# Prompt attention: both value products of a query-block pair in one place, probabilities in one ring of 31 tiles

## The diff under test

A group is now the long and the short part of a pair of blocks (all four units), or one memory unit. The value products of both parts stand together, behind the transposes of the unit that follows the group, with one wait for the probabilities, one for the reciprocals, and two transposes of reciprocals, side by side. VectorE multiplies both blocks of the gates in one pair of instructions, one unit later than before, behind that unit's maxima. The transposed probabilities stand in one ring of 31 tiles in place of four times 8, and a copy into it waits for the group that last used its tiles. The waits of other stages for the last part count groups instead.

```diff
+RING = 31
...
-        probsT = keep("probsT", [P, 4, NT, P])
+        probsT = keep("probsT", [P, RING, P])
         probs = keep("probs", [P, 2, T])
-        rec2 = keep("rec2", [P, 2, P])
+        rec2 = keep("rec2", [P, 2, 2, P])
...
-                    act.wait_ge(o_done, len(PARTS))
+                    act.wait_ge(o_done, len(GROUPS))
...
-        LAST_HEAD_PART = max(g for g, w in enumerate(PARTS) if w.p is not None)
+        Together = namedtuple("Together", "parts first last")
+
+        def groups_of():
+
+            for i, w in enumerate(PARTS):
+                if w.p is None:
+                    yield Together((i,), w.first, w.second)
+                elif w.q < NT // 2:
+                    yield Together((i - 1, i), PARTS[i - 1].first, w.second)
+        GROUPS = list(groups_of())
+        GROUP_OF = [next(g for g, w in enumerate(GROUPS) if w.first <= n <= w.last) for n in range(len(UNITS))]
+        LAST_HEAD_GROUP = max(g for g, w in enumerate(GROUPS) if len(w.parts) == 2)
...
-        def part_done_at(n):
-
-            return PART_OF[n - 1] if n and PARTS[PART_OF[n - 1]].second == n - 1 else None
+        def group_behind(n, late):
+
+            return GROUP_OF[n - late] if n >= late and GROUPS[GROUP_OF[n - late]].last == n - late else None
...
+        TILE_AT, FILL_AFTER, ring, held = [], [], 0, [-1] * RING
+        for n, u in enumerate(UNITS):
+            tiles, last_use = [], []
+            for k0 in range(0, u.nk // P, 4):
+                width = min(4, u.nk // P - k0)
+                if ring + width > RING:
+                    ring = 0
+                last_use.append(max(held[ring:ring + width]))
+                for i in range(width):
+                    held[ring] = GROUP_OF[n]
+                    tiles.append(ring)
+                    ring += 1
+            TILE_AT.append(tiles)
+            FILL_AFTER.append(last_use)
+            assert all(g < 0 or GROUPS[g].last + 1 < n for g in last_use)
...
             def output(g):
-                w = PARTS[g]
-                pe.wait_ge(pt_ev, FILLS[w.second][1])
+                pe.wait_ge(pt_ev, FILLS[GROUPS[g].last][1])
                 if g:
                     pe.wait_ge(o_done, g)
-                if w.p is None:
+                if len(GROUPS[g].parts) == 1:
+                    w = PARTS[GROUPS[g].parts[0]]
                     for t in range(2):
                         for kt in range(2):
                             for r in range(2):
                                 h = 2 * t + r
                                 pe.matmul(ps[64 * r:64 * r + 64, 6, t * P:t * P + P], vm[:, kt, h * 64:h * 64 + 64],
-                                          probsT[:, w.first % 4, 2 * h + kt, :], start=(kt == 0), stop=(kt == 1),
+                                          probsT[:, TILE_AT[w.first][2 * h + kt], :], start=(kt == 0), stop=(kt == 1),
                                           skip_group_check=True)
                     pe.wait_ge(pn_ready, w.second + 1)
                     for t in range(2):
                                            start=True, stop=True, skip_group_check=True)
                     mm.then_inc(o_ready, 1)
                     return
-                pe.wait_ge(prep_ev, PAIR_PIECE[w.p] + 9)
-                for kt in range(w.nk):
-                    for r, n in enumerate((w.first, w.second)):
-                        pe.matmul(ps[64 * r:64 * r + 64, 6, 0:P],
-                                  vh[:, w.p % 2, kt, 64 * r:64 * r + 64], probsT[:, n % 4, kt, :],
-                                  start=(kt == 0), stop=(kt == w.nk - 1), skip_group_check=True)
-                pe.wait_ge(pn_ready, w.second + 1)
-                pe.transpose(ps[:, 6, P:2 * P], rec2[:, g % 2, :], ident[:, :]).then_inc(o_ready, 1)
+                pe.wait_ge(prep_ev, PAIR_PIECE[PARTS[GROUPS[g].parts[0]].p] + 9)
+                for i, w in enumerate(PARTS[k] for k in GROUPS[g].parts):
+                    for kt in range(w.nk):
+                        for r, n in enumerate((w.first, w.second)):
+                            pe.matmul(ps[64 * r:64 * r + 64, 6, (1 - i) * P:(2 - i) * P],
+                                      vh[:, w.p % 2, kt, 64 * r:64 * r + 64], probsT[:, TILE_AT[n][kt], :],
+                                      start=(kt == 0), stop=(kt == w.nk - 1), skip_group_check=True)
+                pe.wait_ge(pn_ready, GROUPS[g].last + 1)
+                for i in range(2):
+                    mm = pe.transpose(ps[:, 6, (3 - i) * P:(4 - i) * P], rec2[:, g % 2, i, :], ident[:, :])
+                mm.then_inc(o_ready, 1)
...
-                if part_done_at(n) is not None:
-                    output(part_done_at(n))
+                if group_behind(n, 1) is not None:
+                    output(group_behind(n, 1))
             ahead_of_last()
-            output(len(PARTS) - 1)
+            output(len(GROUPS) - 1)
...
-                    if n >= 4:
-                        act.wait_ge(o_ready, PART_OF[n - 4] + 1)
+                    if FILL_AFTER[n][f - FILLS[n][0]] >= 0:
+                        act.wait_ge(o_ready, FILL_AFTER[n][f - FILLS[n][0]] + 1)
                     k0 = 4 * (f - FILLS[n][0])
                     k1 = min(k0 + 4, u.nk // P)
-                    act.activation(flat(probsT[:, n % 4, k0:k1, :]), ps[:, 4 + f % 2, 0:(k1 - k0) * P],
+                    t0 = TILE_AT[n][k0]
+                    act.activation(flat(probsT[:, t0:t0 + k1 - k0, :]), ps[:, 4 + f % 2, 0:(k1 - k0) * P],
                                    ACT.Copy).then_inc(pt_ev, 1)
...
+                    i = GROUPS[GROUP_OF[n]].parts.index(PART_OF[n])
                     v.then(dve.reciprocal(stat[:, 9:10], stat[:, 4 + n % 4:5 + n % 4]))
                     dve.wait_ge(pn_ready, n)
-                    dve.tensor_copy(rec2[:, PART_OF[n] % 2, :].rearrange("p (r d) -> p r d", r=2),
+                    dve.tensor_copy(rec2[:, GROUP_OF[n] % 2, i, :].rearrange("p (r d) -> p r d", r=2),
                                     stat[:, 8:10].unsqueeze(2).to_broadcast([P, 2, 64])).then_inc(pn_ready, 1)
 
             def into_mx(g):
-                w = PARTS[g]
                 dve.wait_ge(o_ready, g + 1)
+                w = PARTS[GROUPS[g].parts[-1]]
+                value, rec = (ps[:, 6, a:a + 2 * P].rearrange("p (t n) -> p t n", t=2) for a in (0, 2 * P))
                 if w.p is None:
                     out = mx[:, 8:10, w.q * P:w.q * P + P]
-                    value, rec = (ps[:, 6, a:a + 2 * P].rearrange("p (t n) -> p t n", t=2) for a in (0, 2 * P))
                 else:
-                    out = mx[:, w.p, w.q * P:w.q * P + P]
-                    value, rec = ps[:, 6, 0:P], ps[:, 6, P:2 * P]
+                    out = mx[:, w.p, 0:T].rearrange("p (b n) -> p b n", n=P)[:, w.q:NT - w.q:NT - 1 - 2 * w.q, :]
                 v.then(dve.tensor_tensor(out, out, value, ALU.mult))
                 dve.tensor_tensor(out, out, rec, ALU.mult).then_inc(o_done, 1)
 
             for n in range(len(UNITS)):
                 for k in ISSUE[n]:
                     maxima(k)
+                if group_behind(n, 2) is not None:
+                    into_mx(group_behind(n, 2))
                 invert(n)
-                if part_done_at(n) is not None:
-                    into_mx(part_done_at(n))
                 if HEAD_UNIT[n] is not None:
                     between(HEAD_UNIT[n])
-            into_mx(len(PARTS) - 1)
+            for g in range(len(GROUPS) - 2, len(GROUPS)):
+                into_mx(g)
```

More of the change, by code:

```diff
@@ L1863, in turn @@
                     if n == 2:
-                        pe.wait_ge(o_done, len(PARTS))
+                        pe.wait_ge(o_done, len(GROUPS))
                     for q in range(2):
@@ L2849, in _ @@
                 elif r == 1:
-                    sp.wait_ge(o_ready, LAST_HEAD_PART + 1)
+                    sp.wait_ge(o_ready, LAST_HEAD_GROUP + 1)
                 elif r in (4, 5, 6):
@@ L2860, in _ @@
                 if r == 2:
-                    sp.wait_ge(o_ready, len(PARTS))
+                    sp.wait_ge(o_ready, len(GROUPS))
                     sp.wait_ge(gout_done, 64)
@@ L2932, in _ @@
                 if r == 2:
-                    gp.wait_ge(o_ready, LAST_HEAD_PART + 1)
+                    gp.wait_ge(o_ready, LAST_HEAD_GROUP + 1)
                 elif r >= 3:
```

## The computation

```python
def one_block(args):                       # mla_prompt_attend
    ql, qr, i = args
    s = _mla_scores(ql, qr, latent, k_rope)
    qpos = i * ATTN_BLOCK + jnp.arange(ATTN_BLOCK)
    s = jnp.where(kpos[None, :] <= qpos[:, None], s, -jnp.inf)
    p = jax.nn.softmax(s, axis=-1).astype(latent.dtype)
    return jnp.einsum('bhqk,bkc->bhqc', p, latent)
...
y_a = jnp.einsum('bhtc,chv->bthv', o_lat, w_uv)
y_m = mem_attend(q_m, mem_k, mem_v)        # softmax(q k^T) v, 4 heads, 256 keys
mixed = jnp.concatenate([y_a * jax.nn.silu(g_a), h_b * jax.nn.silu(g_b), y_m * jax.nn.silu(g_m)], axis=-1)
```

## Where the time went without the edit

| before | |
|---|---|
| median of 3 runs | 1396.33 us (1395.34 to 1396.81) |
| span of the profiled execution | 1395.3 us |
| PE busy | 1367.8 us, 98% |
| PEld busy (weight loads, beside PE) | 1237.5 us, 89% |
| DVE busy | 809.7 us, 58% |
| ACT busy | 587.1 us, 42% |
| chain that ended last | PE 84%, DVE 7%, issue 5%, ACT 2% |

### Profiler output for the unedited kernel

One profiled execution on the slowest core, in us unless ns is written; L12 is line 12 of the kernel. 1 busy time (PEld: TensorE's weight loads), 2 busy tenths in 40 slices (PEclk: granted clock), 3 DMA queues, 4 the chain that ended last, 5 costly groups with the idle time before them and its releaser, 6 DMA issues.

```text
span 1395.3 us, 25010 instructions
## 1 busy us (share of the span) xinstructions
PE 1367.8 (98%) x10076; PEld 1237.5 (89%) x10076; DVE 809.7 (58%) x1517; ACT 587.1 (42%) x1052; POOL 114.3 (8%) x213
## 2 busy tenths in 40 slices
PE   9999999999999999999999999999999999999996
PEld 8988999777767667789998898999999999999996
DVE  4486843285665766755885344324445649545676
ACT  4169522256566565533552333115543135212343
POOL 1000000000001305600002000010000010000000
PEclk9999999999999999999999999999999999999998
DMA  6211132210003057645655311133334131124562
GB/s 214 63 31 46 31 124 91 85 33 14 1 2 126 12 151 222 205 139 181 208 198 193 106 32 40 63 62 65 61 61 115 31 107 31 47 68 154 171 211 99
DMA packets 59300, 135.77 MB, mean 97 GB/s; under 512 B 9001, under 2 KB 37898, under 8 KB 58418
## 3 DMA queue, kind: packets, MB, share of 16 engines
q1 hardware_dynamic: 48882, 112.45, 25.2%
q0 software_dynamic: 10160, 21.56, 6.6%
q10 hardware_dynamic: 144, 0.18, 0.0%
HBM read 120.65 MB, written 13.50 MB: 96 GB/s over the span
## 4 chain that ended last, share of the span: by engine, by line
PE 84%; DVE 7%; issue 5%; ACT 2%; DMA 1%; POOLq 1%; POOL 0%; SPq 0%; DVEq 0%; ACTq 0%
PE ps L572 15%; PE ps L574 14%; PE ps L573 14%; PE ps L704 5%; PE ps L706 5%; PE ps L705 5%; PE ps L1118 3%; PE ps L1130 3%; PE ps L1159 2%; PE ps L1288 2%; PE ps L585 1%; PE ps L3209 1%; PE ps L3204 1%; DVE ln_sq L957 1%; PE ps L1627 1%
## 5 line engine op out<-in xcount | busy, mean ns | idle before, releaser
L572 PE MATMUL ps<-x_hi,w_hi 128*128 128x352 f32 x1288 | 425.6, 330 | 0.0
L574 PE MATMUL ps<-x_hi,w_lo 128*128 128x352 f32 x1288 | 414.7, 322 | 0.0
L573 PE MATMUL ps<-x_lo,w_hi 128*128 128x352 f32 x1288 | 414.0, 321 | 0.0
L572 PEld LDWEIGHTS ps<-x_hi,w_hi 128*128 128x128 f32 x1288 | 242.3, 188 | 10.0 <-issue 9.5
L573 PEld LDWEIGHTS ps<-x_lo,w_hi 128*128 128x128 f32 x1288 | 243.2, 189 | 1.3 <-issue 1.0
L574 PEld LDWEIGHTS ps<-x_hi,w_lo 128*128 128x128 f32 x1288 | 242.2, 188 | 0.0
L514 ACT ACTIVATE w_hi<-w_raw 128x1024 fp32r<-128x1024 f32 (+1 forms) x105 | 121.2, 1155 | 246.1 <-PE ps L574 136.3
L520 DVE TENSOR_TENSOR w_lo<-w_raw,w_hi 128x1024 fp32r<-128x1024 f32 (+1 forms) x105 | 141.6, 1348 | 64.5 <-ACT w_hi L514 63.9
L704 PE MATMUL ps<-mx_hi,w_hi 128*128 128x352 f32 x480 | 157.7, 329 | 0.3 <-issue 0.2
L706 PE MATMUL ps<-mx_hi,w_lo 128*128 128x352 f32 x480 | 154.1, 321 | 0.0
L705 PE MATMUL ps<-mx_lo,w_hi 128*128 128x352 f32 x480 | 153.9, 321 | 0.0
(11 more groups left out here) (504 smaller groups left out, 1993.7 us busy)
## 6 DMA issues: line engine op xcount, KB each, us to landing
w_raw<-in_w_out SPq DMA_DIRECT2D x48, 640.0 KB, 3.9
w_raw<-in_w_in SPq DMA_DIRECT2D x57, 512.0 KB, 3.6
page<-in_cache_mla SPq DMA_DIRECT2D x128, 128.0 KB, 2.5
kvs<-in_mem_cache SPq DMA_DIRECT2D x16, 512.0 KB, 4.5
x_res<-in_xT SPq DMA_DIRECT2D x24, 176.0 KB, 2.5
x<-x_next POOLq DMA_DIRECT2D x3, 1408.0 KB, 8.6
x_res<-x SPq DMA_DIRECT2D x24, 176.0 KB, 2.4
w_mem<-in_w_mem SPq DMA_DIRECT2D x2, 2048.0 KB, 10.6
```

The source lines that it names most:

```text
L572: pe.matmul(out, w_hi[:, (u + 1) % 2, kk], x_hi[:, k, chunk(c)], start=(k == 0), stop=False)
L573: pe.matmul(out, w_hi[:, (u + 1) % 2, kk], x_lo[:, k, chunk(c)], start=False, stop=False)
L574: mm = pe.matmul(out, w_lo[:, (u + 1) % 2, kk], x_hi[:, k, chunk(c)], start=False, stop=(k == KX - 1))
```

## Forecast, written ahead of the run

TensorE was taken to set the pace for most of the prompt attention; 4.5 us and 1 us saved less 3 us lost, about 2.5 us, gave 1393.6 us forecast, in 1389.0 to 1397.5.

## On the chip

Slower: a run takes 0.79% more time than it did.

The changed kernel took 1408.58 us (median of 6 runs, 1408.5 to 1411.96) beside 1396.57 us of the kernel before (6 runs, 1393.86 to 1399.14): a ratio of 1.0079, 95% interval 1.0066 to 1.0092, 11 us slower. The profiled execution spans 1407.4 us. In some profiled executions TensorE's granted clock stood at half (1.2 in place of 2.4 GHz) for a few us of the stage: here it was 0.57 in 304 to 308 us, before 1.00, and the first eight matmuls of scores, ahead of all that the change moves, took 5.37 us in place of 3.67. So the traces are compared by waits, and the times by ratios.

What follows compares the result with a forecast made beforehand.

Steps and rivals of the forecast that it cites:

- TensorE sets the pace: Prompt attention: TensorE's scores, transposes and value products set the pace for most of the stage, with VectorE's maxima in between.
- the matmuls stay: Prompt attention: the change leaves the number of matmuls as it is.
- the longer block of products gives the other engines no later scores: Prompt attention: the joined value products delay no scores for other engines; no cost was put on this.
- The sum: Whole change: 4.5 us and 1 us saved, 3 us lost, about 2.5 us gained.
- the way to the other side: Prompt attention: multiplication waits and lost filling of TensorE's pauses cost 7 us or more, 1398 us; slower had chance 0.18.
- the memory attention's value products would wait for VectorE's multiplications of the gates: Memory units among the heads: TensorE waits for later multiplications in five places, about 3 us lost.
- joining saves 4.5 us of pauses: Value products: 16 parts follow directly behind another, two 0.17 us pauses each, 5.4 us at most, perhaps 4.5.
- VectorE's freed waiting gives 1 us: Prompt attention: VectorE no longer waits 0.63 us for a block's values and multiplies half as often, perhaps 1 us gained.

Runs made afterwards that it cites:

- both orders undone: Changed kernel with the long block's value products and the gates' multiplications both back where they were: 1394.6 us, ratio 0.998 to the kernel before.

## Review

### Why the prediction was wrong

Forecast were 1393.6 us (the terms summed give 1393.8), 1389.0 to 1397.5, even odds of faster and 0.18 for slower; measured were 1408.58 us, ratio 1.0079 (1.0066 to 1.0092).

The main cause is the place of the long block's value products. In the kernel before they stood behind the transposes of the first unit of the short block (a unit is one head's block of 128 queries), and TensorE, whose matmuls stand in the trace in the order in which the kernel writes them, worked on them while VectorE and ScalarE made maxima and exponentials for the following units. The change moved them behind the first unit of the next pair of blocks. With these products alone put back the kernel took 1397.9 us, ratio 1.0009, so 0.70% or 9.8 us came back by that; with VectorE's multiplications also where they were, the same step was worth 0.66% (1.0046 to 0.998). TensorE's waits for ScalarE were 5.7 us in the kernel before, 11.8 in the changed one, and 2.0 with the products put back.

Point by point:

- That TensorE sets the pace, and that the matmuls stay: right. It was busy 1368.9 us against 1367.8.
- That the longer block of products gives the other engines no later scores, and costs nothing else: this is the step that failed. The sum, 4.5 us and 1 us saved and 3 us lost, has no term for what the long products cover where they stand. That loss stood only in the way to the other side, where it and the later multiplications together were put at 7 us, 1398 us in all; put back one at a time, the two gave 9.8 and 4.6 us. The cover could be read in the kernel before. For a unit against 1024 keys the scores ended at about 409.0 us, the exponential at 411.94, and TensorE came to its transposes at 412.94: 1.0 us to spare, with 1.4 us of products and reciprocals in between. Take them away and TensorE waits 0.4 us by these numbers; in the changed kernel it waited 0.62 us at this unit, where the exponential also ended later behind its scores (3.17 us against 2.93).
- That no later scores follow from it was wrong as well. VectorE's waits for scores grew from 21.3 to 78.2 us. With the scores put ahead of the 36 products these waits were 53.9 us and 6.1 us of time came back; what went were TensorE's waits on VectorE, 4.0 to 0.2 us and 1.7 to 0.3, since VectorE came earlier to its multiplications, while the waits for ScalarE stayed (10.2 us of 10.7).
- That the memory attention's value products would wait for VectorE's multiplications of the gates, now a unit later, for 3 us in five places: right in mechanism and nearly in size. The trace has 4.0 us in four waits, and with the multiplications put back the kernel took 1403.1 us, 4.6 us less (4.0 us less when the long products had been put back too).
- That joining saves 4.5 us of pauses, one ahead of the products and one ahead of the reciprocals' transpose at each of 16 joins: the pauses went as counted, and what that is worth was measured for half of them. The weight loads' idle time ahead of both was 11.0 us in the stage before and 5.3 in the changed kernel. With both orders undone and the ring, the joint multiplications and the joint reciprocals kept, only the pauses ahead of the reciprocals are gone (5.5 to 2.7 us), and the kernel took 1394.6 us, 2.8 us (1.3 to 4.3) under the kernel before. What the pauses ahead of the products are worth was not measured by itself.
- That VectorE's freed waiting gives 1 us: there in the waits, but outweighed. With the long products where they were, TensorE's waits for ScalarE were 4.5 us with the multiplications in their old place and 2.0 with them a unit later; the same step cost 3.5 us of waits on the multiplications and made the kernel 4.0 us slower. VectorE's own waits for value products and reciprocals fell by 40.4 us (45.7 to 5.3), and it waited 56.9 us more for scores: it had been waiting for TensorE in one place and now waited in another.

TensorE's busy share of the whole span hardly shows this: 98% before, 97% after. The busy time of each engine from the first scores to the end of the stage, kernel before and then the changed one (columns: window, length, PE, PEld, DVE, ACT, POOL, granted clock, DMA share, GB/s):

```profile
303.00:528.00 225.00, 218.60 (x1758) 158.57 (x1759) 142.21 (x443) 137.29 (x359) 22.93 (x47) 1.00 0.17 53
```

```profile
303.00:542.00 239.00, 219.95 (x1766) 160.88 (x1766) 138.04 (x415) 136.96 (x360) 23.84 (x48) 0.99 0.17 52
```

The second window reaches 8 matmuls further. Over the whole execution TensorE's idle time, span less busy time, is 27.5 us before and 38.5 after: 11.0 of the 12.1 us by which the two profiled executions differ. The Trainium skill (Perfetto Trace Analysis, Identifying the Most-Contended Engine) holds the matmuls' busy share to be a poor measure of how close a kernel is to the engine's limit, and recommends the arithmetic done as a share of the peak and the weight loads' busy share. The two shares do lie apart here: 158.57 of 225 us, 70%, for the weight loads beside 97% for the matmuls before, and 67% beside 92% after. How much room that leaves no run here shows.

### What to carry to other kernels

Before moving work of an engine that runs in written order, ask what it covers where it stands: take the end of the producer's last step, the time at which the engine arrives, and the length of the work moved; if that length is more than the time to spare, the difference comes back as a wait there (0.62 us at the unit read here). Joining two blocks of work saves a pause of 0.17 us or two, and here took away 1.4 us of cover. When an engine off the critical path waits less, look for the wait that took its place before counting it as a gain.

### What was not expected of the hardware

Two moves of the order that gave back 4.6 and 6.1 us alone cost some 17 us together (1420.6 us): gains of single changes in the order of a chain over three engines need not add when both change what stands between the same two steps. Part of that is TensorE's clock, so that a wait can cost more than its length: behind waits of 2.43, 2.02, 1.87 and 2.33 us in that trace the granted clock fell to half for 2 to 4 us, and the same matmuls took 10.6 us more busy time than with the multiplications alone moved. Not every such wait has this behind it: in the kernel before, TensorE waited 2.23 us until 302.82 us, and the granted clock was 1.00 behind it.
